# Order of the mixer's matrices: the convolution's three ahead of the two gate pairs in each five

## What was changed

The plan of matrices becomes c, v, b, gate, gate in each of the four fives. It was gate, gate, c, v, b in the first three and gate, c, v, b, gate in the last. The waits of the first matrix and of the first tap scaling are fitted to that, and in the last matrix two of ScalarE's GELUs come one product later. The matrix numbers at which the state-space work stands are not touched.

```diff
@@ mixer_plan
     for t in range(NT):
         gates = [("gate", t, 2 * t + n) for n in range(2)]
         conv = [(kind, t, None) for kind in ("c", "v", "b")]
-        plan += gates + conv if t < NT - 1 else gates[:1] + conv + gates[1:]
+        plan += conv + gates
     return plan
@@ ScalarE, first_copy
-                    if m == 0:
-                        act.wait_ge(u_kept_done[0], 16)
-                        act.wait_ge(u_kept_done[1], 16)
                     to = stage_block(1, 0)
@@ ScalarE, first_corner
                 act.wait_ge(mixer.operand_used, mixer_op(m) + 5)
+                if m == 0:
+                    act.wait_ge(mixer.evacuated, 1)
@@ ScalarE, scaled_taps
                 for r in (1, 0):
-                    act.wait_ge(sg_saved[r], 16 * gates_before(m))
+                    if gates_before(m):
+                        act.wait_ge(sg_saved[r], 16 * gates_before(m))
+                    else:
+                        act.wait_ge(u_kept_done[r], 16)
@@ ScalarE, the loop over matrices
-                    if last and q_ == 2:
-                        gelu(0)
                     if q_ == 3:
...
                         if last:
-                            gelu(1)
+                            gelu(0)
                             gelu_high(0)
                     if q_ == 4:
                         first_copy(m)
                         if last:
+                            gelu(1)
                             gelu_high(1)
                             gelu(2)
                             gelu_high(2)
```

## The computation

```python
def hybrid_mixer(h, w_in, conv_w, w_conv_out, a_re, a_im, ..., w_out):
    proj = h @ w_in
    gate_b, gate_c, v, u, glog_a, glog_b = jnp.split(proj, cuts, axis=-1)
    y_a = (gate_b * short_conv(gate_c * v, conv_w)) @ w_conv_out   # 3 taps
    s = s5_ssm(u, a_re, a_im, b_re, b_im, c_re, c_im, log_dt) + d_skip * u
    s = jax.nn.gelu(s)
    s = s * jax.nn.sigmoid(s @ w_glu)
    y_b = s @ w_ssm_out
    merged = jax.nn.sigmoid(glog_a) * y_a + jax.nn.sigmoid(glog_b) * y_b
    return merged @ w_out
```

## Baseline

| | before |
|---|---|
| median of 3 runs | 2189.95 us (2186.97 to 2193.44) |
| profiled execution, its time | 2185.31 us |
| profiled execution, span | 2183.5 us |
| TensorE matmul busy | 2112.1 us (97%) |
| TensorE weight load busy | 1735.5 us (79%) |
| VectorE busy | 1212.8 us (56%) |
| ScalarE busy | 694.6 us (32%) |
| GpSimd busy | 1263.5 us (58%) |
| mean granted TensorE clock | 0.99 |

### Its profile

How to read it: one execution, slowest core, us unless ns; L and a number is a source line. 1 busy time by engine, 2 the same in 40 slices (tenths; PEclk the granted TensorE clock), 3 DMA queues, 4 the chain that set the end, 5 groups by cost and what they waited for, 6 DMA issues and landing times.

```text
span 2183.5 us, 27331 instructions
## 1 busy us (share of the span) xinstructions
PE 2112.1 (97%) x9650; PEld 1735.5 (79%) x9650; DVE 1212.8 (56%) x1300; ACT 694.6 (32%) x1076; POOL 1263.5 (58%) x876
## 2 busy tenths in 40 slices
PE   6989999999999999999999999999999999999998
PEld 4768888888887778787778778887888888888887
DVE  6955536363556787877875754438533333333246
ACT  4633131323323453232322421115421313222234
POOL 1555373746556258777876765544853746465560
PEclk8999999999999999999999999999999999999999
DMA  7141425242231333232324354311111211212111
GB/s 290 59 116 49 146 58 174 58 135 76 88 105 58 87 126 99 80 102 78 103 63 158 124 182 146 118 50 33 58 49 39 59 58 51 64 38 67 30 58 77
DMA packets 234940, 197.03 MB, mean 90 GB/s; under 512 B 23060, under 2 KB 207520, under 8 KB 233696
## 3 DMA queue, kind: packets, MB, share of 16 engines
q1 hardware_dynamic: 204416, 154.50, 22.9%
q10 hardware_dynamic: 30432, 41.32, 6.0%
HBM read 169.44 MB, written 25.17 MB: 89 GB/s over the span
## 4 chain that ended last, share of the span: by engine, by line
PE 81%; DVE 9%; ACT 2%; DMA 2%; issue 2%; SPq 1%; POOL 1%; ACTq 1%; DVEq 0%; POOLq 0%
PE unit_b L1327 9%; PE unit_d L1327 9%; PE unit_c L1121 9%; PE unit_d L1121 9%; PE unit_c L1327 7%; PE unit_b L1053 7%; PE unit_a L1327 7%; PE unit_a L1053 4%; PE unit_a L939 3%; PE unit_b L939 3%; PE unit_c L939 2%; PE unit_d L939 2%; DVE s L2755 2%; DMA ada_ring<-in_w_ada 1%; PE unit_c L1347 1%
## 5 line engine op out<-in xcount | busy, mean ns | idle before, releaser
L870 POOL TENSOR_TENSOR w_low<-raw,w_high 128x512 fp32r<-128x512 f32 x200 | 273.7, 1368 | 210.8 <-ACT w_high L1658 195.3
L840 POOL TENSOR_TENSOR w_low<-raw,w_high 128x512 fp32r<-128x512 f32 x96 | 140.4, 1465 | 297.4 <-ACT w_high L1615 297.4
L1658 ACT ACTIVATE w_high<-raw 128x512 fp32r<-128x512 f32 x200 | 126.5, 632 | 398.2 <-PE unit_b L1327 139.6
L821 POOL TENSOR_TENSOR w_low<-raw,w_high 128x512 fp32r<-128x512 f32 x100 | 152.7, 1527 | 89.9 <-ACT w_high L1839 84.0
L870 POOL TENSOR_TENSOR w_low<-w_mixed,w_high 128x512 fp32r<-128x512 f32 x80 | 107.2, 1340 | 66.6 <-ACT w_high L1658 61.4
L2442 DVE TENSOR_TENSOR fg_two<-fg_one,unit_b 128x512 f32<-128x512 f32 x60 | 41.2, 687 | 166.3 <-PE unit_b L1327 166.1
L788 POOL TENSOR_TENSOR w_high<-raw,ones 128x512 fp32r<-128x512 f32 x44 | 63.9, 1453 | 94.0 <-PE unit_b L939 32.0
L1615 ACT ACTIVATE w_high<-raw 128x512 fp32r<-128x512 f32 x96 | 60.1, 628 | 173.6 <-PE unit_c L1121 67.1
L1839 ACT ACTIVATE w_high<-raw 128x512 fp32r<-128x512 f32 x100 | 61.7, 629 | 158.0 <-PE unit_b L1053 77.8
L2442 DVE TENSOR_TENSOR fg_one<-fg_one,unit_d 128x512 f32<-128x512 f32 x80 | 54.7, 684 | 93.3 <-PE unit_d L1327 93.3
L1053 PE MATMUL unit_b<-t_high,w_high 128*128 128x512 f32 x240 | 93.7, 390 | 3.4 <-POOL w_low L821 3.4
(11 more groups left out here) (528 smaller groups left out, 6159.3 us busy)
## 6 DMA issues: line engine op xcount, KB each, us to landing
raw<-in_w_a SPq DMA_DIRECT2D x66, 512.0 KB, 4.6
raw<-in_w_b SPq DMA_DIRECT2D x66, 512.0 KB, 3.9
raw<-in_w_in SPq DMA_DIRECT2D x44, 512.0 KB, 3.9
ada_ring<-in_w_ada SPq DMA_DIRECT2D x84, 256.0 KB, 3.6
ada_first<-in_w_ada SPq DMA_DIRECT2D x8, 1024.0 KB, 14.2
sg_kept<-s ACTq DMA_DIRECT2D x16, 512.0 KB, 2.7
s<-sg_kept ACTq DMA_DIRECT2D x16, 512.0 KB, 3.4
ada_ring_last<-in_w_ada SPq DMA_DIRECT2D x28, 256.0 KB, 3.5
```

Source lines behind the costliest of these rows:

```text
L821: pool.tensor_tensor(low_, mixer_plain(q, slots), high.bitcast(F32), ALU.subtract).then_inc(mixer.operand_low, 1)
L840: pool.tensor_tensor(low_, plain, high.bitcast(F32), ALU.subtract).then_inc(f.operand_low, 1)
L870: pool.tensor_tensor(low_, weight_plain(PRODUCTS[q][0], slots), high.bitcast(F32), ALU.subtract).then_inc(f.operand_low, 1)
L1658: act.activation(operand((RING[n] + q) % 4)[0], weight_plain(PRODUCTS[q][0], slots), ACT.Copy).then_inc(f.operand_high, 1)
```

## A guess before measuring

The prediction took TensorE to bound the kernel, stopping mainly for VectorE's evictions. New waits taken as 28 us, less most of the old 10.3 us, gave net +18 us: 2208 us, range 2197 to 2223.

## Measured

Change in run time: +1.1%.

The changed kernel takes 2216.29 us (median of 4 runs, 2213.11 to 2217.51), the kernel before beside it 2191.69 us: 24.6 us more, a ratio of 1.0113 with a 95% interval of 1.0092 to 1.0134. The profiled execution took 2213.11 us, its span is 2211.3 us.

A forecast was written before the change was run, and what follows sets the result against it.

The forecast's parts named there:

- "b" at 2: Matrix 2: two turn-table halves, about 4 us each, ahead of VectorE's second and third evictions; some 5 us of TensorE wait.
- "b" at 7: Matrices 6 and 7: table halves, turning back, sums and scans make TensorE wait 9 us before the sixth product, up to 6 after.
- "b" at 12: Matrix 12: late matrix 11, then scans and two turnings forth ahead of VectorE's second eviction; 10 to 13 us.
- "b" at 17: Matrix 17: no cost of its own named; the last matrices were to change little, 1 or 2 us either way.
- The sum and its discount: Matrices 2, 7 and 12: 30 to 36 us, taken as 28 because VectorE's operations take less in some rows, with GpSimd quieted.
- The credit for the old places: Matrices 4, 9, 14, 18: the old 10.3 us of waits largely go, since gates now meet what "b" and "v" met.
- "b" at 9: Matrix 9 in the kernel before: its taps were said to meet almost no other work on VectorE.

## Afterwards

### Why the prediction was right, and where its terms were off

The prediction was 2208 us with a range of 2197 to 2223 us, and slower with a chance of 0.84. The kernel took 2216.29 us against 2191.69 us, a ratio of 1.0113 (1.0092 to 1.0134). The direction and the mechanism were forecast; that the size came out close is in part luck, as the terms below show.

**Main cause, forecast and confirmed.** The change moves the "b" matrices, which carry the three-tap convolution on VectorE, from numbers 4, 9, 14, 18 to 2, 7, 12, 17, while the state-space work stays at its numbers. TensorE's sixth product of a matrix waits for VectorE's second eviction, and in a "b" the two tap steps already fill the cover of five products (in the kernel before, TensorE waited 2.9 us in matrix 4 and 3.2 us in matrix 9 for it). Whatever else stands there is paid. With the scans and turnings of matrix 12 left out, and nothing else changed, matrix 12 went from 35.3 to 24.1 us and the kernel from 24.6 to 12.7 us above its kernel before (2200.64 against 2187.96 us). With the two halves of the first turn table moved from matrix 2 to the gate behind it, all work kept, matrix 2 went from 33.2 to 25.6 us and no matrix behind it paid for the table. With only the third five reordered in the kernel before, matrix 12 went from 24.1 to 35.8 us and the time from 2184.46 to 2194.37 us.

**The terms, against the profiled mixer (439.3 us before, 465.0 us after, +25.7 us):**
- "b" at 2, forecast about 5 us: measured 11.1 us in matrices 1 and 2. This term was mis-sized most. The wait at the sixth product was indeed 4.8 us, but another 1.5 us came at the end of matrix 1, 1.2 us for GpSimd, and about 3 us from the granted clock after the wait. With the table halves moved away the first and the last of these went (7.5 us) and the other 3.6 us stayed.
- "b" at 7, forecast 9 us ahead of the sixth product and up to 6 us after it: measured 11.1 us in matrices 6 and 7, but the largest wait was elsewhere. TensorE stood 5.3 us behind matrix 6 for ScalarE's copy of the turned weights, which is queued behind the scaled taps of "b" (and these behind VectorE's last multiplication of matrix 6). Put ahead of them, the copy cost nothing more, and the wait came back as 7.3 us ahead of the sixth product of matrix 7, where it had been forecast. Blaming VectorE's table alone was wrong: with the table moved to matrix 5 as well, the wait was still 5.8 us. VectorE then waited 3.76 us itself for ScalarE's first copy, and the trace has ScalarE issuing eight DMAs (5.45 us) ahead of that copy.
- "b" at 12, forecast 10 to 13 us: measured 11.9 us in matrices 11 and 12, of which 1.6 us are the granted clock after the wait.
- "b" at 17, forecast nothing: measured 3.6 us. The trace shows the same pattern as at 7, ScalarE's DMA issues, 15 of them here, ahead of the first copy. No run took this one apart.
- The sum and its discount. The prediction added these three places up to 30 to 36 us and took 28 us. Its own terms add up to 24 to 33 us (5, then 9 to 15, then 10 to 13), so 28 us is their middle without any discount. The three places measured 34.1 us, 7.3 us of it from the granted clock (below) and 26.8 us without. The discount's ground was that VectorE's operations take less where GpSimd is quiet, and that GpSimd is quiet while TensorE waits. The first half holds: VectorE's same 329 instructions in the mixer were busy for 321.0 us in place of 337.4 us. The second was not seen in matrix 12: during VectorE's second tap step (4.45 us) TensorE did no work at all, and GpSimd was busy for 4.29 us, making the next weights, while at the first step (2.60 us) TensorE worked and GpSimd came out of a pause of 6.8 us for ScalarE's high part.
- The credit for the old places was forecast as most of 10.3 us. It was 13.8 us: the matrices that had been "b", with their neighbours 10 and 19, fell by that. The 10.3 us count waits for VectorE alone; matrix 14 and the last two also waited 1.0 us each for GpSimd. And "b" at 9 did not meet almost nothing, as the prediction had it: a turning (2.19 us) and sums (2.40 us) stood just ahead of its first tap step, and TensorE's longest wait for VectorE in the mixer, 3.2 us, was there.
- The first matrix took 1.6 us more, at a lower granted clock. Of the five kernels that edit the changed one, all with the same first matrix, four had 21.8 us there as before and one 23.4 us, so this is a difference between executions and not the change's.

Together: the forecast net was 28 less 10.3, some +18 us. To it come what it left out (the clock 7.3, "b" at 17 3.6, the first matrix 1.6 us), and from it go the larger credit (3.5 us) and 1.2 us at the three places: +25.5 us, where +25.7 us was measured. So 12.5 us were missing, and 4.7 us of errors the other way kept the result in the range.

**Left out of the sum: the clock.** In the whole mixer of the kernel before the granted clock is 1.00 (2.4 GHz). After, it falls during the long waits and TensorE goes on at 0.50 (1.2 GHz) for some microseconds. The view by windows of the kernel after, behind the wait in matrix 2 (first three), behind the one for ScalarE's copy (fourth and fifth), and behind the one in matrix 12 (last three); columns are the window, its length, busy us of PE, PEld, DVE, ACT and POOL, then the granted clock, the DMA share and GB/s:

```profile
873.00:876.00 3.00, 2.82 (x7) 2.30 (x8) 2.93 (x4) 0.00 (x0) 2.84 (x3) 0.50 0.00 0
876.00:879.00 3.00, 3.00 (x9) 2.27 (x8) 2.93 (x3) 0.27 (x1) 2.41 (x2) 0.52 0.00 0
879.00:882.00 3.00, 3.00 (x18) 2.47 (x17) 2.61 (x5) 0.69 (x2) 1.29 (x1) 1.00 0.02 5
...
975.00:978.00 3.00, 2.46 (x24) 2.46 (x26) 2.93 (x3) 1.39 (x2) 1.09 (x1) 0.50 0.15 23
978.00:981.00 3.00, 3.00 (x16) 2.31 (x13) 2.90 (x4) 0.00 (x0) 0.00 (x0) 0.50 0.39 64
...
1114.90:1117.00 2.10, 2.08 (x5) 1.73 (x6) 2.03 (x3) 0.00 (x0) 0.28 (x1) 0.50 0.00 0
1117.00:1120.00 3.00, 3.00 (x12) 2.40 (x12) 2.24 (x4) 0.63 (x1) 0.00 (x0) 0.87 0.02 5
1120.00:1123.00 3.00, 3.00 (x20) 2.67 (x19) 2.92 (x3) 0.63 (x1) 1.87 (x2) 1.00 0.00 0
```

What that costs is read from the chain of waits after, against the same work at full clock:

```profile
873.18 8.40 PE unit_b L1053 x24
...
891.89 5.44 PE unit_b L1053 x24
...
975.54 3.68 PE unit_c L1435 x32
979.22 6.66 PE unit_a L1053 x24
...
1003.30 5.72 PE unit_a L1053 x24
...
1114.92 7.07 PE unit_b L1053 x24
```

Two products that need 5.44 us took 8.40 and 7.07 us; 32 small matmuls that take 1.97 us in the kernel before, and 1.90 us undisturbed after, took 3.68 us, and the two products behind them 6.66 us in place of 5.7 us. Together that is about 7.3 us, over a quarter of the loss. It is also most of the 10.0 us of added busy time of TensorE, of which 8.7 us lie in the mixer. The waits of the kernel before, at most 3.2 us, left the clock at 1.00 (in the windows from 907 to 910 us and from 1016 to 1019 us, right behind the two longest). The Trainium skill, on the page "TensorE: Matmul & The Clock Gate", section "What's actually happening", says that the array's clock is gated by how busy it has been, with half rate and full rate as the two states; the trace agrees, with 0.50 and 1.00 in the windows that hold no change.

**What stays open.** With matrix 12's scans and turnings left out, the copy put first and both turn tables moved, the kernel stood at 2187.10 us against 2183.06 us. What is left is mostly in matrices 7 (27.3 against 19.2 us) and 17 (24.5 against 19.4 us), where ScalarE's DMA issues stand ahead of the copy. That they cause it is read from the traces; they were not moved.

### What to carry to other kernels

When side work is pinned to the numbers of a loop and the loop's items are reordered, the items with the longest chain meet new neighbours. Price each new meeting by the chain that the bottleneck engine waits for (here taps, then the second eviction), on every engine that feeds it and with DMA issues counted as that engine's time, and move the side work along with the items: one table moved by one matrix, with all the work kept, gave 7.5 us back in its matrix. A wait that is removed shows whether it was the cause only if the next wait does not grow by as much: putting ScalarE's copy first took 7.1 us from one matrix and gave 5.6 us to the next.

### What the runs showed of the hardware

**A pause of TensorE can be paid twice.** The waits of 4.8, 5.3 and 9.6 us left TensorE at a granted clock of 0.50 when it went on, and added 3.0, 2.7 and 1.6 us. A longer wait did not cost more behind it. For shorter waits this varies between executions: a wait of about 3 us in matrix 4 left the clock alone in the kernel before (22.2 us), and the same one where only the third five was reordered was followed by a matrix of 25.1 us in all, at a mean granted clock of 0.88 from 885 to 914 us. A wait of 2.45 us in the first matrix of the changed kernel was followed by 1.6 us of loss, at 0.89 from 806 to 821 us.

**A tap step of VectorE takes turns with GpSimd.** The taps come as the same two instructions each time. The view by windows of the kernel after, each window one tap step (columns as above):

```profile
1095.79:1098.39 2.60, 2.60 (x13) 2.17 (x12) 2.56 (x2) 2.60 (x5) 1.00 (x1) 1.00 0.00 0
1107.40:1111.85 4.45, 0.00 (x0) 0.00 (x0) 4.41 (x2) 0.49 (x1) 4.29 (x3) 0.52 0.00 0
...
1223.16:1227.65 4.49, 2.89 (x12) 2.04 (x12) 4.45 (x2) 0.43 (x1) 4.33 (x3) 1.00 1.03 411
```

A step takes 2.56 us with GpSimd busy for its last 1.0 us, and 4.4 us with GpSimd busy throughout, 1.7 times as long, whether TensorE works (the last row) or stands (the second). What decides is not how long GpSimd is busy beside it but who starts first. The second step in the chain of waits, and GpSimd's timeline beside it:

```profile
1107.40 2.25 DVE s L2756
1109.68 2.18 DVE s L2756
...
1107.30 1.27 POOL L821 TENSOR_TENSOR w_low<-raw,w_high 128x512 fp32r<-128x512 f32 x1
1108.65 2.12 POOL L815 TENSOR_TENSOR raw<-mixer_mixed,raw 128x512 f32<-128x512 f32 x1
```

VectorE's first multiply-add starts 0.1 us behind a GpSimd instruction and ends 1.08 us after it; GpSimd's next ends 1.12 us after that, and VectorE's second 1.08 us after that one. Over the eight profiles the 73 multiply-adds of the taps that started while a GpSimd instruction ran took 2.17 to 2.30 us, each ending 1.08 us after that instruction. The other 55 took 1.28 to 1.29 us, 25 of them although GpSimd started within them and ran on. Those GpSimd instructions took 1.5 to 2.2 us, where GpSimd's quickest of the same form took 1.3 us, and ended 1.12 to 1.16 us after the multiply-add. These numbers are those of two engines of which each waits for the other's running instruction to end. The Trainium skill, on the page "GPSIMD Engine Reference", section "1. Specifications", says that GpSimd shares its SBUF interfaces with VectorE, with contention for VectorE's instructions that have two SBUF inputs; the trace agrees, with these numbers.
